# Token chunks of 384, 384 and 320 for the convolution projections of a hybrid decoder step, and their row maxima dealt out anew

## What was changed

The three token chunks of every projection of D become 384, 384 and 320 tokens wide in place of 512, 512 and 64. The third chunk now holds 256 prompt tokens and the 64 sample tokens, so `gate_input` and `convolve` each do it in two parts, four pairs of instructions for the latter. The 14 statistics that stand in the steps come after steps 0 to 7 and 9 to 14 in place of 0, 1, 3, 4, 6, 7, 9, 10 and 12 to 17: none beside the last three steps.

```diff
-        dh_T = [at(tail_w + 512, 512), at(R_XR + 2 * (2 + SEQ), 512), at(R_XR + 2 * (2 + SEQ) + 512, NS)]
+        dh_T = [at(tail_w + 512, 384), at(R_XR + 2 * (2 + SEQ), 384), at(R_XR + 2 * (2 + SEQ) + 384, 320)]
...
-        CHUNKS = [(0, 512), (512, 512), (SEQ, NS)]
+        CHUNKS = [(0, 384), (384, 384), (768, 320)]
+        assert sum(n for _, n in CHUNKS) == TOK
...
-        STATS_AFTER.update({N_ROWJ + i: int(i % 3 < 2 or i >= 14) for i in range(18)})
+        STATS_AFTER.update({N_ROWJ + i: int(i not in (8, 15, 16, 17)) for i in range(18)})
...
@@ gate_input(f, c)
-                src = d_bank(i)[:, 0:cn]
-                dh = dh_T[c]
-                if c0 < SEQ:
-                    dst = z_p[:, f, 2 + c0:2 + c0 + cn]
-                else:
-                    dst = z_s[:, f, :, 2:2 + TN]
-                    src = src.rearrange("p (b t) -> p b t", b=NB)
-                    dh = dh.rearrange("p (b t) -> p b t", b=NB)
-                nc.vector.tensor_tensor(dst, src, dh, ALU.mult).then_inc(z_used, 1)
+                prompt = min(cn, SEQ - c0)
+                ins = nc.vector.tensor_tensor(z_p[:, f, 2 + c0:2 + c0 + prompt], d_bank(i)[:, 0:prompt],
+                                              dh_T[c][:, 0:prompt], ALU.mult)
+                if prompt < cn:
+                    src, dh = [a[:, prompt:cn].rearrange("p (b t) -> p b t", b=NB) for a in (d_bank(i), dh_T[c])]
+                    ins = nc.vector.tensor_tensor(z_s[:, f, :, 2:2 + TN], src, dh, ALU.mult)
+                ins.then_inc(z_used, 1)
...
@@ convolve(f, c)
+                prompt = min(cn, SEQ - c0)
+                parts = [([z_p[:, f, c0 + j:c0 + j + prompt] for j in range(3)], conv_y[:, 0:prompt],
+                          yd_T[:, f, c0:c0 + prompt], d_bank(i)[:, 0:prompt])]
+                if prompt < cn:
+                    parts.append(([z_s[:, f, :, j:j + TN] for j in range(3)],
+                                  *[a.rearrange("p (b t) -> p b t", b=NB) for a in (
+                                      conv_y[:, prompt:cn], yd_T[:, f, SEQ:TOK], d_bank(i)[:, prompt:cn])]))
+                for sh, y, _, _ in parts:
+                    ins = nc.vector.tensor_scalar(y, sh[0], cw[:, f, 0:1], None, ALU.mult)
+                link(ins)
+                for j in range(1, 3):
+                    for sh, y, _, _ in parts:
+                        ins = nc.vector.scalar_tensor_tensor(out=y, in0=sh[j], scalar=cw[:, f, j:j + 1], in1=y,
+                                                             op0=ALU.mult, op1=ALU.add)
+                    link(ins)
+                for _, y, out, ps in parts:
+                    ins = nc.vector.tensor_tensor(out, ps, y, ALU.mult)
+                ins.then_inc(z_used, 1)
```

## What the kernel has to compute

```python
a_u, a_v, b_q, b_k, b_v, b_f, c_q, c_kv, c_g, d_h, d_b, d_c = in_proj(x, w_in)   # h = x @ w_in, D_MODEL = 1024
...
def short_conv(z, past, w):
    zp = jnp.concatenate([past.astype(z.dtype), z], axis=1)
    t = z.shape[1]
    y = sum(w[j] * zp[:, j:j + t] for j in range(CONV_W))        # CONV_W = 3
    return y, zp[:, -(CONV_W - 1):]
...
y_conv, conv_state = short_conv(d_c * d_h, past, conv_w)         # 256 channels; prompt: past = 0, sample: past = state
y_d = d_b * y_conv
mixed = jnp.concatenate([y_a, y_b, y_c, y_d], axis=-1)
```

## Where the time went without the edit

| | before |
|---|---|
| time, median of 3 runs (lowest to highest) | 1202.98 us (1201.7 to 1204.54) |
| span of the profiled execution | 1197.8 us |
| TensorE (PE) busy | 1117.2 us, 93% |
| VectorE (DVE), ScalarE (ACT) busy | 491.9 us, 41%; 412.4 us, 34% |
| the 18 steps: first matmul starts, last ends | 290.12 us, 425.87 us |
| granted TensorE clock at 340-350, 350-360, 360-370 us | 0.94, 0.88, 1.00 |
| granted TensorE clock at 400-410, 410-420 us | 0.66, 1.00 |
| granted TensorE clock at 430-440, 440-450 us | 0.67, 0.78 |
| TensorE idle before 440.05 us, for ScalarE's exponentials of pass two | 5.05 us |

### One profiled run, no edit

The page is one execution under the profiler, slowest core; times in us unless marked ns, Lnnn a source line. Parts: engine busy times, 40 slices in busy tenths (PEclk is TensorE's granted clock), DMA queues, the critical chain, the costliest instruction groups (busy, mean ns, idle before and its releaser), DMA issues.

```text
span 1197.8 us, 15007 instructions
## 1 busy us (share of the span) xinstructions
PE 1117.2 (93%) x4726; PEld 599.6 (50%) x4727; DVE 491.9 (41%) x1009; ACT 412.4 (34%) x761; POOL 134.1 (11%) x201
## 2 busy tenths in 40 slices
PE   8999999999999979999999799999489999999991
PEld 7646755444555434445555445555444444444440
DVE  2112434346544442342235313334612656565664
ACT  0101333447222144443433101111023565656563
POOL 4100000000000010000000000000002334343432
PEclk9999999999999879999999889999579999999996
DMA  8313332532110041015432635212376579888822
GB/s 251 91 36 112 101 141 71 183 128 54 71 70 1 3 75 45 28 54 19 125 87 71 202 117 175 59 48 80 126 251 213 197 261 388 297 291 271 301 100 80
DMA packets 120298, 157.90 MB, mean 132 GB/s; under 512 B 30618, under 2 KB 93402, under 8 KB 120218
## 3 DMA queue, kind: packets, MB, share of 16 engines
q1 hardware_dynamic: 92778, 103.98, 28.4%
q10 hardware_dynamic: 16416, 30.17, 7.0%
q0 software_dynamic: 11056, 23.10, 5.6%
HBM read 139.47 MB, written 52.73 MB: 160 GB/s over the span
## 4 chain that ended last, share of the span: by engine, by line
PE 64%; DMA 11%; DVE 7%; issue 7%; SPq 4%; ACT 3%; POOL 1%; ACTq 1%; POOLq 0%; DVEq 0%
PE psum_all L1447 19%; PE psum_all L1958 10%; PE psum_all L1563 8%; DMA arena<-slot_rows,partner_now 5%; PE psum_all L1518 4%; PE psum_all L1594 3%; PE psum_all L1628 3%; PE psum_all L2044 2%; DMA arena<-x_scratch,tok_now 2%; PE psum_all L1652 2%; DVE arena L2741 1%; SPq L789 1%; SPq L792 1%; PE psum_all L1620 1%; DMA arena<-in_w_out 1%
## 5 line engine op out<-in xcount | busy, mean ns | idle before, releaser
L1447 PE MATMUL psum_all<-arena 128*128 128x512 f32 (+7 forms) x800 | 232.4, 462 | 0.0
L2044 PE MATMUL psum_all<-arena 128*128 x400 | 180.0, 603 | 3.0 <-DMA arena<-in_w_exp_gate 1.4
L1447 PEld LDWEIGHTS psum_all<-arena 128*128 128x128 f32 (+1 forms) x800 | 129.4, 180 | 89.4 <-issue 63.2
L1958 PE MATMUL psum_all<-arena 128*128 128x512 f32 (+1 forms) x288 | 121.2, 604 | 0.2 <-DMA arena<-in_w_out 0.2
L2044 PEld LDWEIGHTS psum_all<-arena 128*128 128x128 f32 x400 | 75.4, 194 | 90.3 <-issue 90.2
L1117 ACT ACTIVATE psum_all<-psum_all,neg_max 128x128 f32<-128x128 f32 (+7 forms) x96 | 65.7, 684 | 136.6 <-DVE neg_max L2176 136.2
L1563 PE MATMUL psum_all<-arena 128*128 128x512 f32 (+1 forms) x288 | 100.5, 504 | 0.0
L2032 PE MATMUL psum_all<-arena 128*128 x200 | 90.4, 594 | 1.1 <-ACT arena L1392 1.1
L1958 PEld LDWEIGHTS psum_all<-arena 128*128 128x128 f32 (+1 forms) x288 | 51.3, 188 | 63.9 <-issue 63.2
L1563 PEld LDWEIGHTS psum_all<-arena 128*128 128x128 f32 x288 | 48.0, 196 | 49.1 <-issue 48.7
L2176 DVE TENSOR_REDUCE neg_max<-psum_all 128x1 f32<-128x128 f32 (+7 forms) x96 | 65.1, 719 | 1.7
(11 more groups left out here) (414 smaller groups left out, 1487.2 us busy)
## 6 DMA issues: line engine op xcount, KB each, us to landing
slot_rows<-slot_rows ACTq DMA_DIRECT2D x8, 2048.0 KB, 8.7
arena<-in_w_exp_gate SPq DMA_DIRECT2D x16, 1024.0 KB, 8.4
arena<-in_w_exp_up SPq DMA_DIRECT2D x16, 1024.0 KB, 11.7
arena<-in_w_exp_down SPq DMA_DIRECT2D x16, 1024.0 KB, 14.3
slot_rows<-arena ACTq DMA_DIRECT2D x24, 512.0 KB, 6.1
arena<-in_x_prompt SPq DMA_DIRECT2D x16, 512.0 KB, 4.2
arena<-in_w_in SPq DMA_DIRECT2D x2, 2048.0 KB, 11.4
arena<-in_cache_nsa_kv SPq DMA_DIRECT2D x64, 64.0 KB, 1.8
```

Source lines behind the costliest of these rows:

```text
L1447: ins = nc.tensor.matmul(row_bank(j)[p0:p0 + n, 0:cn], xT[:, k, tok0(t):tok0(t) + n], wv[:, k, c0:c0 + cn], start=(k == 0), stop=(k == KD ...
L1958: ins = nc.tensor.matmul(psum[2 * (t % 2) + i][p0:p0 + n, :], lhs, wo[:, k, i * 512:(i + 1) * 512], start=(k == 0), stop=(k == KD - 1), ti ...
L2044: ins = nc.tensor.matmul(psum[0][:], xT_slot[:, k, :], arena[:, bass.ds(w_at + k * 2 * F, 2 * F)], start=(k == 0), stop=(k == KD - 1))
```

## Measured

The edit saved 1.3% of the run time.

The changed kernel takes 1186.38 us (median of 4 runs, 1185.16 to 1187.49) against 1202.4 us of the kernel before in the same comparison: 16.0 us less, a ratio of 0.9871 with a 95% interval of 0.9845 to 0.9898, which is clear of noise. In a second comparison it took 1186.35 us against 1201.66 us, a ratio of 0.9866 (0.9847 to 0.9884).

What follows compares the result with a forecast made beforehand. TensorE was taken to pace the 18 steps, then to wait for the compression weights requested after the last convolution. Gains of 5.8 + 6 + 2.4 - 1.9 = 12.3 us off 1203.0 gave about 1190.5 us, range 1185 to 1197.

Steps and rivals of the forecast that it cites:

- Three waits of a gate: In the 18 steps, TensorE's waits behind 64-column steps, 2.06 + 1.89 + 1.89 = 5.8 us, were to go.
- The columns give 1.0 us in each of six sets of three steps: In the 18 steps, three steps were to fall from 16.3 to about 15.2 us, 6 us in all.
- The slow step of 9.51 us: A low-clock step soon after the last of the three waits was to return to 7.13 us, gaining 2.4 us.
- One more statistic ahead of the last convolution: The statistic that stood behind step 17 was to stand ahead of it, costing 1.9 us.
- TensorE alone would gain more behind that: Behind the last convolution, the last sum and logarithms lie beside steps 15 to 17; a 5.05 us exponentials wait goes.
- it will wait about 8 us there: At the compression weights' load, TensorE was to wait some 8 us in place of 1.63.
- That load keeps its distance of 21.5 us from the last convolution: Compression weights, requested only after the last convolution, were to stay 21.5 us behind it, limiting the gain to the convolution's.
- Nothing behind it is tied to absolute time: Past the load of the compression weights, the whole 12.3 us gain was to carry through to the end.
- the forecast's 12.3 us: At the last convolution, which ended at 428.6 us, the summed gain: 5.8 + 6 + 2.4 - 1.9 us.
- the low clock terms: In the 18 steps, the forecast counted 2.4 us, for the one step of 9.51 us returning to 7.13 us.

## Afterwards

### Why the prediction was right, and where its sum was off

The prediction was 1190.5 us (1185 to 1197; its sum gives 1190.7), faster; the kernel takes 1186.4 us, inside the range. The direction and the place were right; part of the agreement is luck, as errors of either sign stand in the sum. The place is the 18 steps that make the projections of the convolution, between which TensorE also makes gates and the scores of statistics. The main cause of the gain is that the token chunks became even: with 384, 384 and 320 columns VectorE finishes its maximum, scaling and gate within every step, TensorE no longer waits behind a step of 64 columns and stays at the high clock, and the weights' columns cost less. With the widths alone the kernel took 1182.9 us against 1204.3 of before on the same chip; with the new places of the statistics alone, 1214.0.

Point by point, as the prediction had it:

- Three waits of a gate, each behind a 64-column step, go, 5.8 us: they went; the 18 steps have one wait of 0.16 us left. Right. A kernel with 480, 480 and 128 columns kept them (1.89, 1.83 and 1.83 us), with the low clock behind two of them, and took 1195.3 us, 12.4 us more than with 384, 384 and 320 on the same chip, at nearly the same cost of the columns. A fourth wait of before, behind the last step, isn't in the prediction; it was 2.24 us and is 2.63 us.
- The columns give 1.0 us in each of six sets of three steps, 6 us: too large. From start to start a set took 2 x 7.06 + 1.79 = 15.91 us (read from the lines of before below) and takes 2 x 5.36 + 4.50 = 15.22 us: 4.1 us in all. I had taken durations, which hold the drain of the last matmul (2.00 us where the next could start after 1.79), for the cost of a step.

```profile
298.46 7.13 PE L1563 MATMUL psum_all<-arena 128*128 128x512 f32 x16
305.52 1.35 PE L1518 MATMUL psum_all<-arena 64*128 64x512 f32 x8
306.80 8.92 PE L1563 MATMUL psum_all<-arena 128*128 128x64 f32 x32
315.65 1.55 PE L1518 MATMUL psum_all<-arena 64*128 64x512 f32 x8
...
350.17 8.15 PE L1563 MATMUL psum_all<-arena 128*128 128x512 f32 x16
...
399.22 2.95 PE L1518 MATMUL psum_all<-arena 64*128 64x512 f32 x8
```

- The slow step of 9.51 us comes back to 7.13 us, 2.4 us: right in kind, too small. Three more pieces of the steps were slow and are not: another step (8.15 us, 1.0), a statistic (2.95 us against 1.98), the gate behind the first wait (1.75 against 1.00 us). The low clock cost 5.1 us in the steps, twice my term. It could have been seen: the granted clock of before was 0.94 and 0.88 between 340 and 360 us, and the sum counted only the 0.66 of 400 to 410 us. The granted clock is 1.00 from 290 to 410 us now.
- One more statistic ahead of the last convolution, 1.9 us against it: right, it takes 1.91 us from start to start. Together: 5.7 + 4.1 + 5.1 - 1.9 = 13.0 us of the 14.2 us by which the 18 steps became shorter (135.8 to 121.6 us); the rest lies in smaller pieces, such as the drains ahead of the waits.
- TensorE alone would gain more behind that, but the load of the compression weights decides, and it will wait about 8 us there: that the load decides is right and shown. It waited 7.97 us. That this is so near to 8 is luck: with the distance of 21.5 us that the prediction kept for the load, the same trace would have a wait of 11 us. With the two small inputs of the compression loaded before the last convolution that wait was gone and the time was 1175.0 us, 11.3 us below the changed kernel. In the traces the stretch up to the first compression matmul became 11.5 us shorter, of which 0.8 us belong to a low clock in front of the wait, which the loads don't explain.
- That load keeps its distance of 21.5 us from the last convolution: this step failed. It is 18.5 us, and 18.8 us in a second execution. The three other kernels whose load stood where it was (the widths alone, the statistics alone, and 480, 480 and 128 columns) had 19.4, 19.4 and 19.8 us, so before's 21.5 us is the one that stands out. The parts that shrank are the issue of the small load behind the large one (10.5 to 8.9 us) and the last load's landing (5.4 to 4.2 us). Why was not found out: no experiment separated it.
- Nothing behind it is tied to absolute time: right, as far as single traces tell. From the first compression matmul to the last matmul of the experts it was 704.8 us and is 705.9 us, and in the other traces 703 to 707.3 us; to the end of the span it was 731.2 us and is 734.1 us, in the others 730.3 to 733.9 us. The low clock behind the longer wait gives back 1.05 us before that (16.1 us of gain at the first use of the load, 15.05 us at the first compression matmul).

In the traces the forecast's 12.3 us became 13.1 us at the last convolution: the low clock terms were too small by 2.7 us and the columns too large by 1.9 us, and the smaller pieces of 1.2 us went against a first step that began 1.2 us later in the trace after (290.12 and 291.35 us; 289.81 to 291.13 us in the others). It became 16.1 us at the first use of the load, which came 3.0 us sooner, 15.05 us at the first compression matmul, and 12.1 us at the end of the span, where the rest took 2.9 us longer, within the 4 us by which that stretch differs from trace to trace. The 16.0 us by which the times differ, 3.7 us more than forecast, can't be split in this way: the profiled execution of before is a short one, and its kernel's spans spread over 10 us. How much low clock the usual execution of before has in the steps was not measured. So the low clock and the sooner load are found to be larger gains than forecast, but that they make up the 3.7 us is not shown.

What the prediction didn't say is that the second half of the change is worth nothing as it stands. Moving the statistics away from the last three steps takes the last sum and its logarithms off TensorE's path (a wait of 5.80 us for exponentials becomes one of 0.29 us). But it puts one more statistic ahead of the last convolution, on which the load hangs, and the load ends all. On the traces the full change reaches the first compression matmul 2.5 us later than the widths alone (160.2 against 157.7 us from the first step); by the times it is 1186.4 against 1182.9 us, taken on different chips, their ratios' intervals just overlapping, 0.9847 to 0.9884 and 0.9777 to 0.9855. So the move gains nothing here; that it costs some us is likely, not shown. With the small loads ahead the same move pays: 1175.0 us with it, 1179.9 us without it, ratios of 0.9751 (0.9711 to 0.9791) and 0.9815 (0.9799 to 0.9831), and 148.7 against 153.6 us from the first step to the first compression matmul.

A step of 64 columns costs as much as one of 128 (1.79 and 1.78 us), which fits the price of a weight load: 1.78 us for 16 instructions are 111 ns each. The Trainium skill, TensorE: Matmul & The Clock Gate, section LDWEIGHTS (loading the stationary operand), puts the nanoseconds that the load of a stationary operand takes at its columns divided by 1.2, from which I estimate 107 ns for 128 columns. The trace agrees in the pace, 111 to 112 ns, though it gives each single load 190 ns; that it is the load that sets the pace is argued from this, not shown.

### What to carry to other kernels

Cut a dimension that other engines work beside into even pieces, not into full ones and a remainder: a short remainder costs more than its share (64 columns cost here what 128 do), and gives the engine that shares the loop no time to finish, so that the leading engine waits and often runs at the low clock behind the wait. Before moving work off a path, look for the next request that hangs on the same event: here a transfer issued at the last convolution ended later than all that was moved, so taking 5.8 us of waiting off TensorE gained nothing until two small loads were issued ahead. Take costs of pipelined steps from start to start, and price a short wait with the slow pieces behind it.

### What was not expected of the hardware

- The granted clock can fall behind waits of about 2 us, but not behind each: in the kernel before, a wait of 1.89 us was followed by matmuls at full speed and the next, of the same length, by a step of 9.51 us. After the change the same wait of 2.63 us was followed by a group of 1.74 and 1.78 us in two executions and, with the small loads ahead, by one of 1.13 us, though the two kernels took the same 124.20 us up to there.
- Taken together the waits were worth more than twice their length: between 480, 480, 128 and 384, 384, 320 columns, 5.55 us of waits went and the 18 steps became 12.9 us shorter (132.2 to 119.3 us), though their columns cost 1.0 us more.
- The issue of a small load on SyncE's queue lasted 8.9 to 10.5 us where it stood right behind the first of two large loads of 512-byte rows, and 1.8 to 2.6 us behind the second. Issued ahead of them, the small loads took 0.42 to 0.58 us each, and the two large ones took 9.8 to 10.0 us together (in one trace 0.9 us for the first and 8.7 us for the second): the queue is held behind the first large load, whatever stands next.
